# Two projection steps multiplied in quarters between the modulation products

## The diff under test

The second step no longer follows the first: both are multiplied by quarters of the sum over features (`pair(s, j)`: feature tiles 2j and 2j+1), placed between modulation products. To that end the units are numbered so that the first two steps share the order 0, 2 and 1, 3; two weight units are loaded ahead of the third modulation group and one more ahead of the fourth; the first remote chunks are loaded later, from the loop over the steps; the splits of units 0 to 3 stand between the modulated pairs; the modulation sums go to side banks 2 and 3 instead of `blk[1]`; and the remote norms start one step later and lie two steps apart.

```diff
-        units = list(range(unit, unit + n))
+        units = [j, j + 2] if kind == "q" and j < 2 else list(range(unit, unit + n))
...
-        STEP_OF = [0, 1] + [3 + (u - 2) * 9 // 4 for u in range(2, NU)]
+        STEP_OF = [0, 2] + [4 + 2 * (u - 2) for u in range(2, NU)]
         for u in range(1, NU):
-            SQUARED_AT[STEP_OF[u] - 1].append(u)
+            SQUARED_AT[STEP_OF[u] - 1 if u > 1 else 0].append(u)
...
-        for u in range(3, NU):
+        for u in range(2, NU):
             for k in range(2):
                 X_AT[STEP_OF[u] - 4 + k].append((u, k))
 
         def ahead(s):
 
+            if s.i < 2:
+                return ([4, 5], [6])[s.i]
...
                 load_mod(0)
                 load_mod(1)
                 sp.dma_start(wif, w_if).then_inc(wif_loaded, 16)
+                load(0)
+                load(1)
                 load_mod(2)
-                load(0)
+                load(2)
                 load_mod(3)
-                load(1)
-                load(2)
+                load(3)
+                load(4)
                 sp.dma_start(x1, x_ctx).then_inc(x_loaded[1], 16)
-                load(3)
+                load(5)
                 sp.dma_start(cst[:, N_FIRST:], consts[:, N_FIRST:]).then_inc(more_const_loaded, 16)
-                load_x(2, 0)
-                load_x(2, 1)
-                load(4)
-                load(5)
                 sp.wait_ge(m_used, MOD_UNITS)
...
                 high_pair(0)
+                split(0)
+                split(1)
                 high_pair(1)
-                split(0)
+                split(2)
                 high_pair(2)
-                split(1)
+                split(3)
                 high_pair(3)
-                split(2)
...
-                        last = nc.tensor.matmul(blk[1][q:q + 32, j % 2, cols], csil[:, 4 * half + k, :], w_mod_at(m)[:, k * DH:(k + 1) * DH],
+                        last = nc.tensor.matmul(side[2 + j % 2][q:q + 32, cols], csil[:, 4 * half + k, :], w_mod_at(m)[:, k * DH:(k + 1) * DH],
...
-                for m in range(5, 9):
+                for m in range(5, 8):
                     mod_products(m)
                 turn_rows(1)
-                for m in range(9, 13):
+
+                def pair(s, j):
+
+                    pe.wait_ge(pair_ready, j + 1)
+                    pe.wait_ge(w_split, s.units[j // 2] + 1)
+                    first_products(s, 2 * j)
+                    last = first_products(s, 2 * j + 1)
+                    if j % 2:
+                        last.then_inc(w_used, 1)
+
+                q0, q1 = STEPS[0:2]
+                pair(q0, 0)
+                pair(q1, 0)
+                for m in range(8, 10):
+                    mod_products(m)
+                pair(q0, 1)
+                pair(q1, 1)
+                for m in range(10, 12):
                     mod_products(m)
                 turn_rows(2)
-                for m in range(13, MOD_UNITS):
+                for m in range(12, 14):
                     mod_products(m)
-                q0 = STEPS[0]
-                pe.wait_ge(w_split, 1)
-                pe.wait_ge(pair_ready, 1)
-                first_products(q0, 0)
+                pair(q0, 2)
+                for m in range(14, MOD_UNITS):
+                    mod_products(m)
                 turn_rows(3)
-                for K in range(1, KT):
-                    if K % 2 == 0:
-                        pe.wait_ge(pair_ready, K // 2 + 1)
-                    if K == 4:
-                        last.then_inc(w_used, 1)
-                        pe.wait_ge(w_split, 2)
-                    last = first_products(q0, K)
-                last.then_inc(w_used, 1)
+                pair(q1, 2)
+                pair(q0, 3)
+                pair(q1, 3)
 
                 for s in STEPS:
...
-                    if i:
+                    if i >= 2:
                         block_products(s, SCALED_AT[i])
```

More of the change, by code:

```diff
@@ L859, in block_products @@
                     b = blk[s.p]
-                    if s.i >= 2:
-                        pe.wait_ge(*block_read(STEPS[s.i - 2]))
+                    pe.wait_ge(*block_read(STEPS[s.i - 2]))
                     if s.kind == "gate":
@@ L1263, in take_rows @@
                         dve.wait_ge(mod_turned, j - 1)
-                    nc.vector.tensor_copy(mod_rows[:, j % 2, :], blk[1][:, j % 2, :]).then_inc(rows_taken, 1)
+                    nc.vector.tensor_copy(mod_rows[:, j % 2, :], side[2 + j % 2]).then_inc(rows_taken, 1)
                 def make_mod(j):
@@ L1642, in _ @@
                 make_mod(1)
+                split(0)
                 modulate_pair(1)
+                split(1)
+                low_pair(1)
                 dve.wait_ge(wif_hi, 1)
                 nc.vector.tensor_tensor(few_if[1], wif, few_if[0].bitcast(F32), ALU.subtract).then_inc(wif_split, 1)
-                low_pair(1)
                 take_rows(2)
-                split(0)
+                split(2)
                 make_mod(2)
```

## The program it belongs to

```python
mod_ctx = jax.nn.silu(c_ctx)[None] @ w_ada[l] + b_ada[l]
mod_lat = jax.nn.silu(c) @ w_ada[l] + b_ada[l]
...
def mixer_layer(x, mod, C0, n0, m0, n_chunks, norm_g, w_in, b_if, ...):
    shift, scale, gate = jnp.split(mod, 3, axis=-1)
    h = rmsnorm(x, norm_g) * (1 + scale[:, None]) + shift[:, None]
    q, k, v, o, z_a, g_if, u, v_b, z_b, g_a, g_b = split_cols(h @ w_in)
    ...
    h_a, Cn, nn_, mn = mlstm_bidir(heads(q) * (DH_A ** -0.5), heads(k), heads(v), if_pre, C0, n0, m0, n_chunks)
    ...
    merged = jax.nn.sigmoid(g_a) * (y_a @ w_proj_a) + jax.nn.sigmoid(g_b) * (y_b @ w_proj_b)
    return x + gate[:, None] * (merged @ w_out), Cn, nn_, mn
```

## Where the time went without the edit

| | us |
| --- | --- |
| time before (median of 3) | 843.79 |
| the profiled execution | 845.01 |
| its span, slowest core | 843.4 |
| TensorE (PE) busy | 812.0 |
| weight loads (PEld) busy | 732.1 |
| VectorE (DVE) busy | 407.1 |
| ScalarE (ACT) busy | 276.4 |
| GpSimd (POOL) busy | 76.0 |

### Its profile

How to read it: one execution, slowest core, us unless ns; L and a number is a source line. 1 busy time by engine, 2 the same in 40 slices (tenths; PEclk the granted TensorE clock), 3 DMA queues, 4 the chain that set the end, 5 groups by cost and what they waited for, 6 DMA issues and landing times.

```text
span 843.4 us, 13180 instructions; the slowest of 8 cores (837.7 to 843.4 us)
## 1 busy us (share of the span) xinstructions
PE 812.0 (96%) x5054; PEld 732.1 (87%) x5054; DVE 407.1 (48%) x686; ACT 276.4 (33%) x403; POOL 76.0 (9%) x77
## 2 busy tenths in 40 slices
PE   3799999999999999999999999999999999999995
PEld 1499999999998888888888888888999999988994
DVE  2556979967352214212422232322533557578663
ACT  1256767676341103111310130111334332235240
POOL 1025534300000000000000000000100000000011
PEclk9689999999999999999999999999999999999997
DMA  8989867546560003100310030002395433346741
GB/s 246 333 257 293 239 223 223 176 143 207 159 194 3 1 1 100 51 1 1 101 50 1 1 98 28 1 0 75 106 316 170 181 127 94 111 170 222 201 134 53
DMA packets 30445, 107.32 MB, mean 127 GB/s; under 512 B 3612, under 2 KB 3868, under 8 KB 29616
## 3 DMA queue, kind: packets, MB, share of 16 engines
q1 hardware_dynamic: 27072, 91.70, 35.8%
q0 software_dynamic: 3312, 14.78, 4.9%
HBM read 97.15 MB, written 9.32 MB: 126 GB/s over the span
## 4 chain that ended last, share of the span: by engine, by line
PE 88%; DMA 4%; DVE 3%; issue 2%; SPq 1%; ACT 1%; POOLq 0%; DVEq 0%; ACTq 0%; POOL 0%
PE blk L882 37%; PE blk L921 28%; PE blk L898 8%; PE side L997 5%; DMA mod_b<-w_mod 2%; PE side L970 2%; DMA wlo_raw<-w_units 2%; PE side L1037 1%; PE blk L854 1%; SPq L479 1%; PE side L1035 1%; ACT whi L661 1%; PE side L1016 1%; DVE wlo L1219 1%; PE side L1057 1%
## 5 line engine op out<-in xcount | busy, mean ns | idle before, releaser
L882 PE MATMUL blk<-whi,hrem 128*128 128x512 f32 x896 | 283.2, 393 | 0.0
L882 PEld LDWEIGHTS blk<-whi,hrem 128*128 128x128 f32 x896 | 168.4, 188 | 36.2
L1219 DVE TENSOR_TENSOR wlo<-wlo_raw,whi 128x1024 fp32r<-128x1024 f32 x119 | 150.9, 1289 | 86.8 <-ACT whi L661 84.9
L882 PE MATMUL blk<-wlo,hrem 128*128 128x512 f32 x448 | 174.9, 390 | 0.0
L921 PE MATMUL blk<-hown,whi 128*128 128x272 f32 (+1 forms) x848 | 170.0, 296 | 0.0
L661 ACT ACTIVATE whi<-wlo_raw 128x1024 fp32r<-128x1024 f32 x119 | 122.6, 1051 | 80.7 <-DMA wlo_raw<-w_units 80.4
L921 PEld LDWEIGHTS blk<-hown,whi 128*128 128x128 f32 x848 | 136.6, 188 | 0.2
L1315 DVE SCALAR_TENSOR_TENSOR kslot<-blk,ew,kslot 128x256 fp32r<-128x256 f32 x56 | 27.0, 482 | 214.9 <-ACT vslot L712 214.9
L921 PE MATMUL blk<-hown,wlo 128*128 128x272 f32 (+1 forms) x424 | 127.6, 301 | 0.6 <-DVE stage L1310 0.6
L710 ACT ACTIVATE kslot<-blk,ew 128x256 fp32r<-128x256 f32 x56 | 26.6, 474 | 257.6 <-PE blk L882 242.4
L882 PEld LDWEIGHTS blk<-wlo,hrem 128*128 128x128 f32 x448 | 84.3, 188 | 17.0
(11 more groups left out here) (267 smaller groups left out, 1005.6 us busy)
## 6 DMA issues: line engine op xcount, KB each, us to landing
wlo_raw<-w_units SPq DMA_DIRECT2D x119, 512.0 KB, 4.5
hrem_raw<-x_rem SPq DMA_DIRECT2D x14, 512.0 KB, 7.3
mod_a<-w_mod SPq DMA_DIRECT2D x12, 512.0 KB, 14.7
own_d<-stage SPq DMA_DIRECT2D x20, 272.0 KB, 5.4
wlo_end_raw<-w_units SPq DMA_DIRECT2D x9, 512.0 KB, 5.7
run_state<-state POOLq DMA_DIRECT2D x4, 514.0 KB, 5.5
state_d<-run_state POOLq DMA_DIRECT2D x4, 514.0 KB, 4.5
Sh<-state_d POOLq DMA_DIRECT2D x4, 514.0 KB, 4.8
```

The lines of the kernel that those rows point to most:

```text
L882: last = nc.tensor.matmul(b[:, c, :], hrem[l][:, 2 * s.g + c, K, :], w_part(r, n)[:, k * 512:(k + 1) * 512], start=(K == 0 and q == 0), st ...
L1219: nc.vector.tensor_tensor(w_part(1, n), w_raw(n), w_part(0, n).bitcast(F32), ALU.subtract).then_inc(w_split, 1)
```

## A guess before measuring

The prediction took the kernel, where the change acts, as bound by transfers, then by TensorE at half clock. Starting the third step at 49.8 instead of 57.6 us would save 7.8 us, all reaching the end: 836 us, range 831 to 842.

## On the chip

New time over old: 1.0101, so slower.

The changed kernel takes 852.81 us (median of 4 runs, 850.68 to 853.72) where the kernel before took 843.79 us: a ratio of 1.0101, with a 95% interval of 1.0088 to 1.0115. It is about 9 us slower.

The account below looks back on a forecast made before the run.

Parts of the forecast that it names:

- at about 44 us by my sum: Before the last quarter of each of the first two steps: the last features were to be ready at about 44 us.
- A second term: First two steps on TensorE: about 12.1 us of products kept, two steps of 6.05 us, over half run in gaps.
- The next start: Third step's start: a transfer, the sixth weight unit at 48.0 us, then split 1.06 and bank clearing 0.60, to 49.8 us.
- The gain of 7.8 us: Third step's start: 49.8 us instead of 57.6 us, 7.8 us earlier.
- The two weight units ahead: Transfers ahead of the last modulation weights: two more weight units of 0.52 MB, costing 3.2 us at 323 GB/s.
- The clock: Steps three to five: gaps between quarter products keep the clock low, losing 10 us of work in some 20 us; 846 us.
- arrived at the end: From the third step on: TensorE is nearly always busy, so all 7.8 us gained were expected at the end.
- cost of the remote norms: Remote norms: last steps kept and only first ones moved, which should cost under 1 us.
- The idea of filling the gaps: First two steps: half and more of their products run on TensorE in gaps while modulation weights still arrive.

## Review

### Why the prediction was wrong

The prediction was 836 us, with a range of 831 to 842, and the kernel took 852.81 us where the kernel before took 843.79 us: the direction was wrong.

**The main cause of the measured outcome is the place of the modulation products on TensorE.** TensorE worked its products off in program order. The change put modulation units 8 to 15 behind quarter products, which themselves wait for features, and features can only come once the modulation products are done. So the third and fourth group of features could no longer be prepared while TensorE worked on the first two; each group went alone through products, copy, turn, modulation and split, and TensorE waited in between and then ran at half pace. The last features were ready at 60.2 us, against 46.9 us before, and the second step ended at 66.95 us against 57.53 us. That is shown by moving these products alone: with units 8 to 11 ahead of the first quarters and 12 to 15 ahead of the second ones, everything else of the change kept, the kernel took 839.47 us instead of 852.81 us, the last features were ready at 48.0 us, and the second step ended at 52.22 us.

**The step that failed** is the sentence that the last features come "at about 44 us by my sum". The one delay that the prediction names for them is that of the transfers, 3.2 us; a modulation product that has its weights and stands behind a waiting quarter on TensorE is put at nothing. (The sentence calls 44 us later; in the kernel before the last features were ready at 46.9 us, so it is earlier.) The change itself had `pair(q0, 2)` ahead of units 14 and 15. With the order mended, units 12 to 15 ran at 40.05 us with no wait for weights; in the changed kernel the last two ran at 51.91 us, some 10 us after their weights had landed, behind a quarter that had waited 2.7 us for features of its own. Of the 16 us by which the sum missed (60.2 against 44 us) the order accounts for 12 (60.2 against 48.0 us); the other 4 us were not taken apart. The Trainium skill ("TensorE: Matmul & The Clock Gate", section "Step-by-step: what each phase is for") says that products stay in program order and that TensorE's queue pulls only weight loads ahead. The trace agrees: no modulation product passed a waiting quarter.

**A second term was too small.** The prediction counted the products of the two steps at 12.1 us, the pace of the second step in the kernel before. Placed between waits, the 96 quarter products took 19.3 us (5.78, 3.20, 3.06 and 7.23 us).

**The next start was not a transfer.** The prediction let the third step wait for the sixth weight unit and a cleared bank, until 49.8 us (its terms, 48.0, 1.06 and 0.60 us, add up to 49.7 us). In the changed kernel the transfers had run dry by then (a share of 0.24 from 46 to 48 us), and the third step followed on the second without a wait. With the modulation products moved ahead the third step also followed on the second at once, at 52.22 us, and the bank's clearing waited for TensorE, not for the split of the sixth unit. The gain of 7.8 us was also reckoned from the slowest core of one execution, where the second step ended at 57.5 us; on the other seven cores it ended at 53.7 to 55.0 us, so that a third step at 49.8 us would have gained them only 4 to 5 us.

**The two weight units ahead** were priced at 3.2 us of later features. They did not decide anything: with all modulation products ahead of all quarters, and the new order of transfers kept, the last features were ready 3.6 us later than before (50.5 against 46.9 us), most of it because the last turn stood behind two quarters, and yet the kernel took 842.64 us, the same as before within the interval of the ratio (0.9993 to 1.0017).

**The clock** was the way to end slower that the prediction named, at 846 us: quarters with gaps keep it low through steps three to five. The kind of loss came, the place was another. The granted clock did fall to 0.50 (1.2 GHz), but at about 48 us, and it was back at 1.00 by 66 us, before the third step; what it slowed were the quarters themselves. Filling TensorE's waits with extra products held it at 1.00, brought the end of the second step from 66.95 us to 62.18 us, and left the kernel at 848.64 us, still slower than before (1.0051, 1.0018 to 1.0085). The extra products themselves ran some 6 us beyond the waits, though, so 4.8 us is less than what the low pace cost; by an estimate from the trace it cost some 10 us. How the loss divides between the waits and the low pace stays open. That the waits came from the order, and the low pace from the waits, is shown: with the order mended, or with the waits filled, the clock did not fall. On the two levels the Trainium skill says the same ("TensorE: Matmul & The Clock Gate", section "What's actually happening"): the default is the throttled state, and activity releases it. The trace agrees: 1.00 in the kernel with filled gaps, 0.50 from 50 to 60 us without them.

**What was right:** from the third step on nearly everything that was lost in front arrived at the end (9.4 us there, about 9 us of time), and no cost of the remote norms two steps apart is seen; a wait of 0.6 us that the kernel before had is gone. The idea of filling the gaps is worth something as well: with the modulation products in front, quarters in the gaps gained about 3 us over quarters behind all of them (839.47 against 842.64 us), less than half of the 7.8 us that were forecast. Why not more was not tested by itself; with the modulation products in front the first 24 quarter products still took 5.95 us (3.02 and 2.93) where 24 at full pace took 3.2 us.

### What to carry to other kernels

When work is moved into an engine's waits, ask first what stands behind it in that engine's own queue: an instruction put in front that waits, or only runs, holds up all that follows, and if what follows feeds the chain that it waits for, the overlap turns into a series. Put the producers of the next stage ahead of the filling work, and work out when each becomes ready from the engine's order as well as from the transfers. A low clock beside such waits may be a consequence and still cost more than the waits do. Filling the waits with idle products can tell the two apart only if the filling ends when the wait would have ended, so compare each wait's end with the start of what follows before reading the result.

### What was not expected of the hardware

Products of the same shape ran at two paces under one recorded clock. In the changed kernel 24 quarter products took 5.78 us from 32.02 us, and 24 more took 3.20 us from 38.88 us, and the granted clock stands at 1.00 for the whole of 30 to 40 us; the first came after TensorE had waited 1.85 us and been busy 8.20 of the 10 us before 30 us. With the waits ahead of them filled, the same first 24 took 3.06 us. So the recorded clock alone did not tell the pace, and the length of one product did. The Trainium skill warns of this ("TensorE: Matmul & The Clock Gate", section "Seeing it yourself"): the trace's events of the clock gate have been seen to be unreliable. These rows agree with it; what set the pace there is not shown.
